# Attention with value sums in rows, a column of ones for the row sums, and normalising in the mixing stage

**Trace summary.** One profiled execution on the slowest core, in us unless ns is written; L12 is line 12 of the kernel. 1 busy time (PEld: TensorE's weight loads), 2 busy tenths in 40 slices (PEclk: granted clock), 3 DMA queues, 4 the chain that ended last, 5 costly groups with the idle time before them and its releaser, 6 DMA issues. The chain is left out here.

```text
span 3988.3 us, 57203 instructions
## 1 busy us (share of the span) xinstructions
PE 3642.7 (91%) x20231; PEld 2805.3 (70%) x20231; DVE 2163.9 (54%) x4098; ACT 1650.4 (41%) x3092; POOL 1384.6 (35%) x896
## 2 busy tenths in 40 slices
PE   7999977877888888899898998999999999999998
PEld 6777744555555555566666776888788788889986
DVE  4323236599998888999994333440443054224411
ACT  3333322556666666666665222331332233223311
POOL 0000010555665555566200002444444444443432
PEclk9999988689999999999999999999999999999999
DMA  4233232110000000000002653334434333433331
GB/s 168 88 94 93 79 92 51 40 38 27 24 21 21 21 18 21 17 18 10 13 12 75 226 194 127 95 116 128 125 93 155 93 113 95 155 122 84 84 106 60
DMA packets 325654, 320.25 MB, mean 80 GB/s; under 512 B 44608, under 2 KB 261520, under 8 KB 325408
## 3 DMA queue, kind: packets, MB, share of 16 engines
q1 hardware_dynamic: 310576, 265.30, 22.7%
q0 software_dynamic: 7552, 25.87, 1.8%
q10 hardware_dynamic: 7344, 26.74, 1.6%
HBM read 247.66 MB, written 70.19 MB: 80 GB/s over the span
## 5 line engine op out<-in xcount | busy, mean ns | idle before, releaser
L1987 DVE TENSOR_SCALAR_CACHE_REDUCE at_hit<-at_score,at_su 128x384 bf16<-128x384 f32 (+13 forms) x406 | 599.6, 1477 | 5.1
L1432 DVE TENSOR_TENSOR ff_a_lo<-ff_prod,ff_a_hi 128x512 f32 (+1 forms) x110 | 411.3, 3739 | 170.6 <-ACT ff_a_hi L1384 170.6
L1287 POOL TENSOR_TENSOR fh_w_lo<-fh_stage,fh_w_hi 128x2048 fp32r<-128x2048 f32 x67 | 309.4, 4617 | 463.3 <-ACT fh_w_hi L1370 463.3
L1719 PE MATMUL at_p_t<-at_ident,at_prob 128*128 128x128 f32 x2176 | 332.9, 289 | 145.3 <-ACT at_prob L1799 144.3
L1287 POOL TENSOR_TENSOR ff_w_lo<-fh_stage,ff_w_hi 128x2048 fp32r<-128x2048 f32 (+1 forms) x68 | 296.4, 4358 | 431.9 <-ACT ff_w_hi L1370 412.6
L1799 ACT ACTIVATE at_prob<-at_prob,at_st 128x1024 f32<-128x1024 f32 (+7 forms) x384 | 343.0, 896 | 168.5 <-DVE at_st L1956 168.0
L1719 PEld LDWEIGHTS at_p_t<-at_ident,at_prob 128*128 128x128 f32 x2176 | 249.8, 145 | 225.9 <-ACT at_prob L1799 194.9
L1896 POOL TENSOR_TENSOR at_rel<-at_rel,at_iws 128x512 f32<-128x512 f32 (+3 forms) x304 | 283.9, 934 | 336.8 <-ACT at_rel L1821 262.4
L1814 ACT ACTIVATE at_probt<-at_p_t 128x512 f32<-128x512 f32 (+3 forms) x640 | 313.2, 533 | 160.4 <-PE at_p_t L1719 157.2
L1380 ACT ACTIVATE ff_prod<-ff_bank 128x512 f32<-128x512 f32 (+1 forms) x110 | 57.1, 519 | 646.1 <-PE ff_bank L97 645.9
L95 PE MATMUL ff_bank<-fh_h_hi,fh_w_hi 128*128 128x512 f32 (+1 forms) x880 | 309.8, 352 | 10.5 <-DVEq L1419 6.9
(11 more groups left out here) (313 smaller groups left out, 7999.2 us busy)
## 6 DMA issues: line engine op xcount, KB each, us to landing
fh_stage<-in_w_gate SPq DMA_DIRECT2D x86, 512.0 KB, 4.0
fh_stage<-in_w_up SPq DMA_DIRECT2D x86, 512.0 KB, 5.2
fh_stage<-in_w_down SPq DMA_DIRECT2D x40, 1024.0 KB, 5.1
pj_xt<-in_xT SPq DMA_DIRECT2D x17, 512.0 KB, 3.8
pj_x<-in_x SPq DMA_DIRECT2D x17, 512.0 KB, 5.0
scr_qT<-pj_qt SPq DMA_DIRECT2D x68, 128.0 KB, 2.3
mx_o<-scr_o SPq DMA_DIRECT2D x17, 512.0 KB, 6.3
mx_x<-in_x SPq DMA_DIRECT2D x17, 512.0 KB, 3.5
```

The lines of the kernel that those rows point to most:

```text
L1287: pool.tensor_tensor(w_lo[a][:, 0:w], stage[a][:, 0:w], w_hi[a][:, 0:w].bitcast(F32), ALU.subtract).then_inc(s_wlo, 1)
L1432: dve.tensor_tensor(a_lo[:, ds(2 * q + a, 1), to], prod[b][:, 0:gr.Nh].unsqueeze(1), a_hi[:, ds(2 * q + a, 1), to].bitcast(F32), ALU.subtr ...
L1719: mm = pe.transpose(p_t[t_turn.at(n, f) % 2][:, b * P:(b + 1) * P], prob[h % 2][:, a + b * P:a + (b + 1) * P], ident[:, :])
L1987: step(dve.tensor_scalar(h_, s_, cand.bitcast(F32), 0.0, ALU.is_ge, ALU.add, cnt))
```

**Old kernel.**

- time, median of 3 runs: 3981.53 us (3974.56 to 3990.64)
- profiled execution, its own time: 3990.07 us
- its span: 3988.3 us
- PE busy: 3642.7 us (91%)
- DVE busy: 2163.9 us (54%)
- ACT busy: 1650.4 us (41%)
- POOL busy: 1384.6 us (35%)
- DMA moved: 320.25 MB

**Reference program.**

```python
# group A (dense): 8 heads;  group B: 8 heads that attend to the 256 best keys of an indexer
p = softmax(s, axis=-1)
o = einsum('bhqs,bshd->bqhd', p, v)
...
o = concatenate([o_a.reshape(b, l, -1), o_b.reshape(b, l, -1)], axis=-1) @ w_o
x = x + o
h2 = rms_norm(x, ffn_norm)
x = x + (silu(h2 @ w_gate) * (h2 @ w_up)) @ w_down
```

**Change tried.** The value product takes the transposed probabilities as weights and streams the values, with a column of ones behind each head's 64 values; the sums come out as 128 rows of 65 columns, the last of them the row sum. Four heads share a PSUM bank, which ScalarE copies to one of two buffers, and these go to a scratch tensor unnormalised. The fold, the copies of halves, the sums taken along with the exponential and the normalising on GpSimd are gone. The last two steps of the search's mask move from VectorE to GpSimd. The mixing stage takes the new rows' tile first, normalises the others on VectorE (reciprocal, then one multiplication of 128 x 1024), and keeps the split rows in two pairs of buffers; its loops are unrolled.

```diff
 # add_values (TensorE, attention)
-                if u == 0:
-                    t_half.wait(pe, n, h)
-                    t_oev.wait(pe, n, h // HA)
+                if u == 0 and h % 4 == 0:
+                    t_sum.wait(pe, n, h // 4)
...
-                    side = blk % 2 * VA
-                    mm = pe.matmul(p_o[side:side + VA, 0:P], vals, probt[t_turn.at(n, f) % 2][:, b, :],
-                                   start=blk < 2, stop=blk + 2 >= t.blocks)
+                    vals = kv["VA"][:, blk, h, :] if h < HA else kv["VB"][:, blk, (h - HA) // (HB // NKV), :]
+                    mm = pe.matmul(to, probt[t_turn.at(n, f) % 2][:, b, :], vals, start=blk == 0, stop=blk == t.blocks - 1)
-            def fold_halves(n, g):
...
-                    mm = pe.matmul(p_o[:, k * VA:(k + 1) * VA], halves[0:rows, k, :], fold[0:rows, :], start=True, stop=True)
 # ScalarE, attention
-                    act.activation(to, to, ACT.Exp, bias=negm[:, h:h + 1], scale=-1.0,
-                                   accum_out=rsum2[:, c, h:h + 1]).then_inc(t_exp.sem, 1)
+                    act.activation(to, to, ACT.Exp, bias=negm[:, h:h + 1], scale=-1.0).then_inc(t_exp.sem, 1)
-                act.activation(halves[0:rows, h % HA, :], p_o[0:rows, 0:P], ACT.Copy).then_inc(t_half.sem, 1)
-                act.activation(out[:, :], p_o[:, :], ACT.Copy).then_inc(t_oev.sem, 1)
+                act.activation(sums[g % 2][:, :, :], p_o[:, 0:4 * (VA + 1)], ACT.Copy).then_inc(t_sum.sem, 1)
 # GpSimd, attention
+            def mask(n):
+                t_choice.wait(pool, n, 1)
+                pool.tensor_scalar(chosen[:, 0:t.W], chosen[:, 0:t.W], -1.0, -NEG, ALU.add, ALU.mult).then_inc(s_mask, 1)
...
+                pool.tensor_tensor(chosen[:, a:t.W], chosen[:, a:t.W], tail[:, TAIL - P:TAIL], ALU.add).then_inc(t_mask.sem, 1)
-                pool.tensor_tensor(o, o, rinv.unsqueeze(2).broadcast_to([P, HA, VA]), ALU.mult).then_inc(t_norm.sem, 1)
 # mix_out
-        ot_hi, ot_lo = m.sb("ot_hi", [P, D], F32R), m.sb("ot_lo", [P, D], F32R)
-        x1, h2 = m.sb("x1", [P, D]), m.sb("h2", [P, D])
+        x1, h2, raw = stage[0][:, 0:D], stage[1][:, 0:D], [stage[2], stage[3]]
+        ot_hi, ot_lo = ([m.sb(f"{name}{a}", [P, D], F32R) for a in range(2)] for name in ("ot_hi", "ot_lo"))
...
+                dve.reciprocal(rinv, both[:, :, VA]).then_inc(s_rinv, 1)
+                dve.wait_ge(s_rinv, r)
+                dve.wait_ge(s_ot, 2 * r)
+                dve.tensor_tensor(o[:, :].rearrange("p (h d) -> p h d", d=VA), both[:, :, 0:VA],
+                                  rinv.unsqueeze(2).broadcast_to([P, HA + HB, VA]), ALU.mult).then_inc(s_on, 1)
...
-            def take_o(i):
-                act.wait_ge(s_ot, i + 2)
-                act.wait_ge(s_y, 2 * (i + 1))
+            def high(r):
+                if r > 1:
+                    act.wait_ge(s_y, 2 * (r - 1))
...
+            for r in range(1, T):          # TensorE
+                if r + 1 < T:
+                    turn_o(r + 1)
+                products(r)
+                turn_h(r - 1)
```

More of the change, by code:

```diff
@@ L995, in mix_out @@
         s_w = [m.sem(f"w{k}_in") for k in range(KD)]
-        s_o, s_x = m.sem("o_in"), m.sem("x_in")
+        s_o, s_x, s_sums = m.sem("o_in"), m.sem("x_in"), [m.sem(f"sums{a}_in") for a in range(2)]
         s_ot, s_y, s_ht = m.sem("o_transposed"), m.sem("products"), m.sem("h_transposed")
+        s_rinv, s_on = m.sem("row_sums_inverted"), m.sem("o_normed")
+        rinv = st[:, 8:8 + HA + HB]
         s_ohi, s_olo, s_hhi, s_hlo = (m.sem(x) for x in ("ot_hi_done", "ot_lo_done", "ht_hi_done", "ht_lo_done"))
@@ L999, in mix_out, with load_sums, load_x @@
         s_x1, s_sq, s_inv, s_rstd, s_h2 = (m.sem(x) for x in ("x1_done", "squared", "mean_inverted", "rstd_done", "h2_done"))
-        s_vec, s_sx, s_sh, s_htc = m.sem("vector_steps"), m.sem("x1_stored"), m.sem("ht_stored"), m.sem("ht_taken")
+        s_vec, s_sx, s_sh = m.sem("vector_steps"), m.sem("x1_stored"), m.sem("ht_stored")
         block = ctx.enter_context(nc.Block())
+        halves = [(n, slice(n * 512, (n + 1) * 512)) for n in range(2)]
         @block.sync
         def _(sp):
[L1006 to L1012, removed]
+            def load_sums(r):
+                a = (r - 1) % 2
+                if r > 2:
+                    sp.wait_ge(s_on, r - 2)
+                else:
+                    sp.wait_ge(s_wlo, 4)
+                sp.dma_start(raw[a][:, :], scr["sums"][ts(order[r], P), :]).then_inc(s_sums[a], 16)
+            def load_x(r):
+                if r:
+                    sp.wait_ge(s_x1, 2 * r)
+                sp.dma_start(x[:, :], io["x"][order[r] * P:(order[r] + 1) * P, :]).then_inc(s_x, 16)
@@ L1014, in _ @@
             sp.dma_start(ident[:, :], io["ident"]).then_inc(s_ident, 16)
-            load_o(0)
+            sp.dma_start(o[:, :], scr["o"]).then_inc(s_o, 16)
             for k in range(KD):
-                sp.dma_start(stage[k][:, :], io["w_o"][k * P:(k + 1) * P, :]).then_inc(s_w[k], 16)
-                if k == 1:
-                    load_o(1)
+                sp.dma_start(stage[k][:, 0:D], io["w_o"][k * P:(k + 1) * P, :]).then_inc(s_w[k], 16)
             sp.dma_start(g_ffn[:, :], io["g_ffn"]).then_inc(s_const, 16)
@@ L1021, in _ @@
             load_x(0)
[L1022 to L1025, removed]
+            load_sums(1)
+            load_sums(2)
+            for r in range(1, T):
+                if r + 2 < T:
+                    load_sums(r + 2)
+                load_x(r)
         @block.gpsimd
@@ L1039, in _, with product_group, products, turn_h @@
         def _(pe):
[L1040 to L1055, removed]
+            def product_group(r, n, k):
+                at, to = slice(k * P, (k + 1) * P), slice(n * 512, (n + 1) * 512)
+                a = r % 2
+                return split_products(pe, p_y[n][:, :], (ot_hi[a][:, at], ot_lo[a][:, at]), (w_hi[:, k, to], w_lo[:, k, to]),
+                                      k == 0, k == KD - 1)
+            def products(r):
+                pe.wait_ge(s_ohi, 2 * (r + 1))
+                pe.wait_ge(s_olo, 2 * (r + 1))
                 for n in range(2):
-                    pe.wait_ge(s_x1, 2 * (i + 1))
+                    pe.wait_ge(s_x1, 2 * (r - 1) + n + 1)
                     for k in range(KD):
-                        at, to = slice(k * P, (k + 1) * P), slice(n * 512, (n + 1) * 512)
-                        mm = split_products(pe, p_y[n][:, :], (ot_hi[:, at], ot_lo[:, at]), (w_hi[:, k, to], w_lo[:, k, to]),
-                                            k == 0, k == KD - 1)
+                        mm = product_group(r, n, k)
                     mm.then_inc(s_y, 1)
[L1064 to L1067, removed]
+            def turn_h(r):
+                pe.wait_ge(s_h2, r + 1)
+                if r:
+                    pe.wait_ge(s_hhi, 2 * r)
+                    pe.wait_ge(s_hlo, 2 * r)
                 for k in range(KD):
@@ L1071, in turn_h, with turn_o @@
                         mm.then_inc(s_ht, 1)
[L1073 to L1076, removed]
-                for k in range(KD):
[L1078 to L1085, removed]
-            turn_o(0)
-            turn_o(1)
[L1089 to L1095, removed]
+            def turn_o(r):
+                if r:
+                    pe.wait_ge(s_on, r)
+                    pe.wait_ge(s_ohi, 2 * r)
+                    pe.wait_ge(s_olo, 2 * r)
+                for k in range(KD):
+                    mm = pe.transpose(p_o[k // 4][:, k % 4 * P:(k % 4 + 1) * P], o[:, k * P:(k + 1) * P], ident[:, :])
+                    if k % 4 == 3:
+                        mm.then_inc(s_ot, 1)
+            pe.wait_ge(s_ident, 16)
+            pe.wait_ge(s_o, 16)
+            turn_o(0)
+            pe.wait_ge(s_ohi, 2)
+            pe.wait_ge(s_olo, 2)
+            for k in range(KD):
+                pe.wait_ge(s_whi, k + 1)
+                pe.wait_ge(s_wlo, k + 1)
+                for n in range(2):
+                    mm = product_group(0, n, k)
+                    if k == KD - 1:
+                        mm.then_inc(s_y, 1)
+            turn_o(1)
+            for r in range(1, T):
+                if r + 1 < T:
+                    turn_o(r + 1)
+                products(r)
+                turn_h(r - 1)
             turn_h(T - 1)
@@ L1099, in _ @@
         def _(act):
[L1100 to L1103, removed]
-            def take_o(i):
-                act.wait_ge(s_ot, i + 2)
-                act.wait_ge(s_y, 2 * (i + 1))
[L1108 to L1113, removed]
+            def high(r):
+                if r > 1:
+                    act.wait_ge(s_y, 2 * (r - 1))
+                for n, to in halves:
+                    act.wait_ge(s_ot, 2 * r + n + 1)
+                    act.activation(ot_hi[r % 2][:, to], p_o[n][:, :], ACT.Copy).then_inc(s_ohi, 1)
@@ L1114, in norm @@
+            def norm(r):
+                act.wait_ge(s_x1, 2 * (r + 1))
+                if r:
```

(159 more changed lines are left out.)

89 lines of the change are left out of this document (35 added, 54 removed).

**After the run.** The edit saved 1.2% of the run time.

The changed kernel takes 3937.24 us (median of 4 runs, 3934.27 to 3939.73) against 3983.52 us before: 46 us less, a ratio of 0.9879 with a 95% interval of 0.9857 to 0.9901. The forecast was 40 us more.

The account below looks back on a forecast made before the run. The prediction took TensorE to become the bound in the attention's later tiles. It summed 3981.5 us + 65 for the attention - 25 for the mixing stage to 4022 us, range 3955 to 4085.

Parts of the forecast that it names:

- The turned product makes 274 us more work for TensorE, 215 us after the folds are taken off.: Attention: 4352 value loads at 0.063 us more each add about 274 us to TensorE; dropping 512 fold loads saves 59.
- The attention grows by 65 us, because TensorE takes over in the later tiles.: Attention: only part of TensorE's 215 us more work shows, so the stage takes 65 us more.
- a discount: Attention: of some 215 us more TensorE work not all shows beside busy VectorE; the stage was put at 65 us more.
- VectorE's was called slack: Attention: VectorE, relieved of the mask's last steps and the inverses, has slack in the later tiles.
- ScalarE's was said to shorten waits only: Attention: dropping ScalarE's copies of halves and sums of exponentials shortens waits but not TensorE's load; no separate size.
- The folds were counted as 59 us of TensorE's load: Attention: the folds' 512 loads go, taking 59 us off TensorE's added work.
- In the later tiles TensorE bounds.: Attention's later tiles: TensorE's work per 200 us window grows to about 200 to 215 us, making it the bound.
- The mixing stage gives 25 us, from a second pair of buffers.: Mixing stage: with two pairs the split runs under the products, saving about 1.6 us in each of 16 tiles.
- The strongest way to the other side: VectorE keeps the pace, only the last tile grows, near 3946 us.: Attention rival: last tile grows 15 us, VectorE's relief gives about 25, plus mixing gain; chance of faster 0.22.

**Why the prediction was wrong.**

The kernel became 46 us faster where 40 us slower was forecast. **The main cause is the work that left the attention with the old form of the value sums and with the mask: three reliefs worth about 90 us, against some 60 to 80 us that the attention costs more with the turned value product when they are put back, and a mixing stage 30 to 38 us shorter.** With VectorE's mask steps and reciprocals put back alone the kernel took 3968.0 us, with ScalarE's sums and copies 3951.7, with the folds 3977.5, against 3937.2 us changed; with all three together 4022.8 us.

*The turned product makes 274 us more work for TensorE, 215 us after the folds are taken off.* Too large. The rate was read rightly: 0.116 us a load, as the fold had shown. But the old product was charged only its sixteen loads (0.053 us each) and not the gap of 0.37 us that the same row of the trace shows in front of them, and which the turned product doesn't have. The period of eight blocks rose by 0.56 us in the last tile, not by 16 x 0.063 = 1.01 us, so by estimate 152 us for all value products, and some 93 after the folds' 59 are taken off. With all three old loads put back, TensorE's busy time over the attention was 127 us above that of the kernel before. The page "TensorEngine Tiling (Array Packing)" of the Trainium skill, section Key Properties, says that a change of the array's tiling mode drains the engine; the old product wrote its two halves of 64 columns by turns and was set between products of full width, and its gaps of 0.37 us before and 0.17 us behind sixteen loads agree with that. The profile names a wait for ScalarE's copies at the first of them, and no run here varies the mode alone, so their cause stays open.

*The attention grows by 65 us, because TensorE takes over in the later tiles.* This is the step that failed. As the price of the turned product alone it was near: with all three old loads put back the attention took 1533 us against 1474 before, 59 more in the traces and 71 to 79 by the timed runs. That was luck: the 65 us were what a discount, for which no number was given, left of the 215 us, and these were too many and had the folds already off. What failed is that the reliefs were put at nothing. VectorE's was called slack: putting 23 us of it back cost 30 us. ScalarE's was said to shorten waits only: putting it back cost 14 to 18 us. The folds were counted as 59 us of TensorE's load and lost in the same discount as the rest, some 18 us at 65 of 215: putting them back cost 40 us. TensorE then had 52 us more to do, and ScalarE waited 55 us for the folds just ahead of an exponential; how the 40 us divide between the two stays open. So the attention became about 20 us shorter in the traces: 20 us in its six smallest tiles, where putting the folds back restored 15, and 11 us less in nine large ones, which is within the chance of a trace, against 11 us more in the last.

*In the later tiles TensorE bounds.* Not alone. With nearly half of the value products left out TensorE had 181 us less to do and the kernel was only 41 us faster, 24 of them in the last tile. In the large tiles TensorE and VectorE are both above 90% busy after the change (941 and 919 of 1003 us), and each waits for the other at times: VectorE 37.8 us for scores from TensorE, TensorE 35.0 us for exponentials from ScalarE, and ScalarE 61.0 us for VectorE. In these runs a microsecond on either one was paid for in part or in full.

*The mixing stage gives 25 us, from a second pair of buffers.* Right in mechanism and nearly in size: 30 to 38 us, with a tile at 12.79 us after 14.38, which is 25 us in 16 tiles, and the rest on the way in. With a single pair of buffers the 1.23 us of idle time came back, a tile took 14.08 us, and the kernel took 3959.6 us, 22 more by the ratios.

*The strongest way to the other side: VectorE keeps the pace, only the last tile grows, near 3946 us.* It was 9 us off, and in part by luck. VectorE's relief, a lighter ScalarE chain and a last tile 11 us longer were seen. But it left out the folds' 40 us, and the turned product costs time outside the last tile too: with all three old loads put back the nine large tiles took 1059 us against 1014 before. The two omissions roughly offset each other. Its reliefs belonged in the sum all the same.

**What to carry to other kernels.**

Where two engines are both busy for most of a stage, as TensorE and VectorE were here for 87% and 92% of the nine large tiles before the change, don't count on the load of one to hide that of the other: price what a change takes off every engine with the same care as what it adds to one, and treat none as slack until a run has shown it. Price a small operation with the wait that it causes on another engine, above all just ahead of the work that everyone needs next: 32 folds of under 2 us each, for which ScalarE stood 55 us, were worth 40 us here. And price a matmul form by the period of the sequence it stands in, from the start of one group to the start of the next, not by its own loads.

**What the runs showed of the hardware that was not expected.**

Float32 weights of 128 columns pass at 0.116 us a load whether 64 or 65 columns stream, and weights of 64 columns at 0.064 us, if the 1.02 us to the next group (2151.03 to 2152.05 us in the trace of before) are shared out over sixteen. The page "TensorE: Matmul & The Clock Gate" of the Trainium skill, section LDWEIGHTS, gives a load's time as its columns divided by 1.2 GHz, whatever the rows. By that rule 128 and 64 columns would take an estimated 107 and 53 ns, which the trace bears out to within some 10 ns.

The three loads put back one by one cost 30, 18 and 42 us, and 89 us together: in a stage with four engines running at once, the costs added up to within the timing's uncertainty, some 20 us for this comparison.
